# A unit of attention counted as three steps instead of two and a half in the order of interleaved expert rows

## The edit

One constant goes from 2.5 to 3. It enters `TICKS`, which goes from 234 to 244, and the share that each unit of attention of half 0 adds to the count. A product still counts one step.

```diff
     AT_FF1 = AT_OUT1 + KC
     PRODUCTS = AT_FF1 + N_FF
     UNITS_ALL = 2 * MEM_UNITS + SWA_UNITS
-    UNIT_SHARE = 2.5
+    UNIT_SHARE = 3
     TICKS = PRODUCTS + UNIT_SHARE * UNITS_ALL
```

## The computation

```python
def block(t):                        # 128 tokens; first block, experts
    ...
    a = jax.nn.gelu(jnp.einsum('tpkd,td->tpk', u[idx], t), approximate=False)
    return jnp.einsum('tpk,tpkd->td', (g * a), v[idx])
...
for i in range(DEPTH_2):             # second block, two layers
    h = rmsnorm(x, norm_mix[i])
    ...                              # layer 0: short convolution; layer 1: windowed attention
    y_mem = _mem_attention(q_mem, mk, mv)
    x = x + jnp.concatenate([y_tok, y_mem], axis=-1) @ w_out
    h = rmsnorm(x, norm_ffn[i])
    x = x + (jax.nn.silu(h @ w_gate[i]) * (h @ w_up[i])) @ w_down[i]
```

## Baseline

| | us |
|---|---|
| median of 3 runs | 2951.08 |
| lowest and highest | 2947.34 and 2961.06 |
| span of the profiled execution | 2795.5 |

### One profiled run, no edit

One profiled execution on the slowest core, in us unless ns is written; L12 is line 12 of the kernel. 1 busy time (PEld: TensorE's weight loads), 2 busy tenths in 40 slices (PEclk: granted clock), 3 DMA queues, 4 the chain that ended last, 5 costly groups with the idle time before them and its releaser, 6 DMA issues.

```text
span 2795.5 us, 43937 instructions
## 1 busy us (share of the span) xinstructions
PE 2315.5 (83%) x16544; PEld 1716.6 (61%) x16544; DVE 1932.2 (69%) x4249; ACT 959.6 (34%) x1666; POOL 1067.1 (38%) x1029
## 2 busy tenths in 40 slices
PE   7999989894555556665759889769999999999998
PEld 5788877464111111113748777527778899986998
DVE  3566876998766667767988777654445776665665
ACT  4555663211000000002224334334334654455544
POOL 0000002457777777777567655575650000000000
PEclk8999999997788889987869999879999999999999
DMA  7432126799999999999989999999996455541564
GB/s 302 150 139 79 47 84 245 292 361 410 409 409 409 409 409 409 409 409 342 355 297 404 408 408 409 389 375 368 408 408 212 139 178 189 186 168 58 178 190 143
DMA packets 225235, 810.36 MB, mean 290 GB/s; under 512 B 24704, under 2 KB 30720, under 8 KB 223232
## 3 DMA queue, kind: packets, MB, share of 16 engines
q0 software_dynamic: 147456, 536.94, 49.3%
q1 hardware_dynamic: 77568, 270.61, 27.0%
HBM read 805.35 MB, written 2.10 MB: 289 GB/s over the span
## 4 chain that ended last, share of the span: by engine, by line
PE 38%; DMA 23%; DVE 14%; issue 4%; POOL 2%; ACT 1%; SPq 0%; DVEq 0%; POOLq 0%; ACTq 0%
DMA pe_ring<-in_v,pe_vidx 12%; PE ps L1984 9%; PE ps L1985 9%; PE ps L1986 9%; DMA pe_ring<-in_u,pe_idx 7%; DVE pe_ring L2817 6%; PE ps L1924 5%; DVE la_w_lo L2865 3%; DMA pe_more<-in_u,pe_idx 1%; PE ps L2063 1%; PE ps L1879 1%; PE ps L704 1%; POOL pe_ring L1817 1%; POOL pe_ring L1811 1%; PE ps L2072 1%
## 5 line engine op out<-in xcount | busy, mean ns | idle before, releaser
L1984 PE MATMUL ps<-la_h_hi,la_w_hi 128*128 128x256 f32 x1856 | 533.3, 287 | 30.8 <-DVE la_w_lo L2865 21.0
L1811 POOL DMA_INDIRECT pe_ring<-in_u,pe_idx x419 | 446.6, 1066 | 286.6 <-DVE pe_dots L2817 135.8
L1924 PE MATMUL ps<-pe_ring,pe_spot 128*32 128x512 f32 x1616 | 396.3, 724 | 184.3 <-DMA pe_ring<-in_v,pe_vidx 162.3
L1985 PE MATMUL ps<-la_h_lo,la_w_hi 128*128 128x256 f32 x1856 | 525.9, 283 | 0.0
L1986 PE MATMUL ps<-la_h_hi,la_w_lo 128*128 128x256 f32 x1856 | 525.9, 283 | 0.0
L2865 DVE TENSOR_TENSOR la_w_lo<-la_w_raw,la_w_hi 128x1024 fp32r<-128x1024 f32 (+1 forms) x368 | 439.9, 1196 | 94.1 <-ACT la_w_hi L2441 93.1
L2441 ACT ACTIVATE la_w_hi<-la_w_raw 128x1024 fp32r<-128x1024 f32 (+1 forms) x368 | 379.7, 1034 | 324.0 <-DMA la_w_raw<-in_down 91.6
L1817 POOL DMA_INDIRECT pe_ring<-in_v,pe_vidx x404 | 418.8, 1037 | 172.2 <-issue 104.7
L1984 PEld LDWEIGHTS ps<-la_h_hi,la_w_hi 128*128 128x128 f32 x1856 | 356.9, 192 | 66.2 <-DVE la_w_lo L2865 35.8
L2817 DVE CUSTOM_DVE_ANT_0 pe_ring<-pe_ring,ps 128x1024 f32<-128x1024 f32 x249 | 297.7, 1218 | 119.2 <-DMA pe_ring<-in_u,pe_idx 115.7
L1985 PEld LDWEIGHTS ps<-la_h_lo,la_w_hi 128*128 128x128 f32 x1856 | 354.4, 191 | 0.4
(11 more groups left out here) (419 smaller groups left out, 3798.7 us busy)
## 6 DMA issues: line engine op xcount, KB each, us to landing
la_w_raw<-in_gate SPq DMA_DIRECT2D x88, 512.0 KB, 4.7
la_w_raw<-in_up SPq DMA_DIRECT2D x88, 512.0 KB, 4.3
la_w_raw<-in_down SPq DMA_DIRECT2D x64, 448.0 KB, 3.9
la_w_raw<-in_a_in SPq DMA_DIRECT2D x40, 512.0 KB, 6.7
wring<-in_w_in SPq DMA_DIRECT2D x32, 512.0 KB, 6.2
la_w_raw<-in_down SPq DMA_DIRECT2D x32, 512.0 KB, 3.8
wring<-in_wq SPq DMA_DIRECT2D x22, 512.0 KB, 7.3
xT<-in_w_mod_rows SPq DMA_DIRECT2D x8, 1024.0 KB, 4.9
```

The source lines that it names most:

```text
L1811: pool.indirect_dma_start(row(n), None, io["u"], bass.IndirectOffsetOnAxis(idx[:, t, j:j + 1], 0)).then_inc(land[GATHERS[n][0]], 16)
L1924: return pe.matmul(ps[PER * grp:PER * grp + PER, half, :], spot[:, j // TOKENS % 2, grp, lo:lo + PER], row(n)[:, half * 512:(half + 1) * 5 ...
L1984: pe.matmul(slot(n), parts_hi[:, n % SPLIT, i, :], hi[:, k, :], start=first, stop=False)
L1985: pe.matmul(slot(n), parts_hi[:, n % SPLIT, i, :], lo[:, k, :], start=False, stop=False)
```

## Expected

Transfers were taken to set the pace beside half 0, so what leaves one stage is paid in another: +1.5, -9.8, +10.4 and about -5 us sum to -2.9 us, giving 2948 us, between 2931 and 2964 us.

## Timing with the edit

New time over old: 1.0042, so close to no change.

| | us |
|---|---|
| before, median of 22 runs | 2950.9 |
| changed, median of 22 runs | 2966.55 |
| ratio of changed to before, 95% interval | 1.0042 [1.0027, 1.0057] |
| profiled execution of the changed kernel: device time, span | 2971.89, 2970.1 |

The change makes the kernel slower by 0.42%, 12 us by the ratio and 16 us by the medians; 2948 us were predicted, between 2931 and 2964. One of the 22 runs of the changed kernel, 3240.47 us at a granted clock of 0.707 where the others have 0.881 to 0.890, stays out of the ratio.

The account below looks back on a forecast made before the run.

Parts of the forecast that it names:

- first products and first attention: Start of half 0: 1.3 more rows worked off by the end of the first attention, in VectorE's stretch, +1.5 us.
- products between the attentions, 7.6 rows fewer: The 88 products between the two attentions: 7.6 fewer rows at 1.29 us of transfer each, -9.8 us.
- second attention, 12.1 rows more: Second attention: 15.6 us of added transfer, partly taken up by room in the stage, +10.4 us.
- products behind, 5.9 rows fewer: Products after the second attention: 5.9 fewer rows, 7.6 us if transfers bind, 2.7 us if TensorE does; about -5 us.
- its 135 us have room for 10.3 us at 408 GB/s. I take half of the room: Second attention: half of 10.3 us of room set against 15.6 us of added transfer, leaving +10.4 us.
- the middle of two prices: Products after the second attention: about -5 us, between 7.6 us if transfers bind and 2.7 us if TensorE does.
- The strongest way to the other side: Second attention bound by gathers at 377 GB/s: +16.8 us, products behind return only 2.7; about 2957 us, no separate chance.

## Review

### Why the prediction was wrong

The main cause: the change moves rows of experts from the products of half 0 (the first 256 tokens of the second block) into its two attentions, and while indirect gathers are in flight the second attention can't take more rows at the price of their transfer. In profiles of both kernels it took 127.5 us with 81.1 rows and 153.2 us with 93.2, 25.7 us more for 12.1 rows (2.1 us each), while a row (one gather, 512 KB) takes 1.29 us at 408 GB/s; in a kernel with 56.6 rows more there it was 1.66 us a row. What goes beyond the 15.6 us of transfer, 10.1 us, is matched in size by late hand-offs: a semaphore that one matmul of attention raises and the next one waits for arrives up to 8.5 us late. In these waits alone TensorE idled for 14.4 us of the stage before and for 27.5 us after, 13.1 us more. The test: with the gathers beside half 0 replaced by direct loads of the same number of bytes (128 rows in sequence instead of the chosen ones), these waits were gone, the stage took 103.6 us at two and a half steps and 117.4 us at three, and the kernels took 2921.86 and 2924.29 us. With the gathers the change costs 12 to 16 us; without them 2.4 us in the median, where anything from about -3 to +10 us fits the scatter of the runs.

Point by point, what was predicted and what profiles of the two kernels showed (gathers first, then direct loads; two and a half steps against three):

| term | predicted | gathers | direct loads |
|---|---|---|---|
| first products and first attention | +1.5 us | +5.0 | +3.1 |
| products between the attentions, 7.6 rows fewer | -9.8 us | -3.4 | -9.7 |
| second attention, 12.1 rows more | +10.4 us | +25.7 | +13.8 |
| products behind, 5.9 rows fewer | -5 us | -1.4 | -0.9 |
| half 0 | -2.9 us | +26.0 | +6.3 |

- The step that failed is "its 135 us have room for 10.3 us at 408 GB/s. I take half of the room". That was the term of the second attention, +10.4 us, and it measured +25.7. The second attention of the timed kind of execution has no such room: its rate fell from 360 to 324 GB/s when rows were added, while TensorE's waits for late semaphores grew from 14.4 to 27.5 us. The prediction took DMA idle time for room without asking what kept the transfers from it. With direct loads the stage ran at 401 and 407 GB/s and 12.1 rows cost 13.8 us: there was little room in that case either.
- That step rested on a profile whose span, 2795.5 us, lay 155 us under the timed runs. In that execution no semaphore was late (0 of 115 in the stage, which took 111.4 us). A second profile of the same kernel had 2942.3 us, 127.5 us in the stage and 26 late or unrecorded. The gap between the page's span and the times stood beside the profile and was not weighed. The 135 us were also not the attention alone: on that page it ran from 1785 to 1897 us, and the stretch read (1795 to 1930) takes in 33 us of products; of GpSimd's wait of 7.8 us that was read there, 0.3 us lie in the attention.
- The -9.8 us for 7.6 rows fewer between the attentions, at 1.29 us a row, was right for transfers alone: the direct loads gave -9.7. With gathers only 3.4 us came back: 7 us in the first 76 of the 88 products, while the other 12 took 4 us more; why is not shown.
- Behind the attention the middle of two prices was taken (-5). TensorE is busy for 159 of 160 us there, and 1.4 and 0.9 us came back: even the smaller of the two prices, 2.7 us, was more than that.
- In the first attention the 3.0 added rows cost 3.4 us in both pairs, as VectorE's work on them would (its busy time there grew by 3.4 and 3.6 us); its products, with 1.7 rows fewer, gave nothing back. The prediction counted only the 1.3 rows of difference.
- The strongest way to the other side, a second attention bound at its present rate, was priced at 2957 us. It was the right stage and too small: 1.39 us a row where 2.1 and 1.66 were measured.
- The measured +0.42% lies within the half per cent that had the chance of 0.67, but that is luck: it is the balance of terms of which the largest was missed by 15 us, and the forecast went the other way.

What stays open: what it is in an indirect gather that makes other engines' semaphores late, and why the first profiled execution, with the same gathers, had no late ones. The direct loads differ from the gathers in more than one way: they need no indices, read rows in sequence instead of scattered ones, and take GpSimd 0.52 us each instead of 1.09. Which of these counts was not tested, nor how much of the 23.9 us beyond TensorE's 14.4 us of waits is GpSimd's shorter issue. The trace also loses update records in the stretches where updates are late, and no run shows whether the recording itself has a part in the lateness; the time that the direct loads save (26.6 us in the medians) is that of the timed runs. The exact size is not settled either: one profile of each kernel gives 26 us for half 0, the timed runs 12 to 16 us, and the profiles with direct loads come from another chip than the second profile of the unchanged kernel; on the two chips the unchanged kernel took 2948.46 and 2946.83 us.

In the trace such a wait begins where the matmul ends. The Trainium skill, Perfetto Trace Analysis, section "Tensor Engine Instruction (MATMUL, LD_WEIGHTS)", says that a matmul's slice ends at an estimated time and that its semaphore's way to the other engines lies outside the slice. The trace agrees: the slice ends at 1990.20 us and the matmul that needs the update starts at 1994.78 us; with direct loads the same gap is 0.04 us.

### What to carry to other kernels

Lay a profile's span beside the timed runs before a rate is read from it; where they disagree by more than the runs scatter, take a second profile first. When work is moved between a stage of long products and a stage of short dependent steps, price it at what the receiving stage pays for one more unit: here 0.67 us a row on average from 36 to 81 rows and 1.66 us from 81 to 138; where between them the price bends was not measured. Low use of the transfers in a chain of hand-offs need not be room.

### What the runs showed of the hardware

In every profile but the first, while indirect gathers were in flight, semaphores raised by TensorE, VectorE and ScalarE were late in the trace or had no update recorded; where the next matmul shows the delay it was up to 8.47 us in the chain shown. With direct loads of 512 KB in their place, issued by the same engine, every update in half 0 stood within 1 us of its raise. Replacing 430 of the 1024 gathers, those beside half 0, took 0.78% off the kernel [0.9901, 0.9942], though the number of bytes was the same, and GpSimd's busy time in the second attention fell from 87.28 us (80 instructions) to 40.91 us (78). The Trainium skill, DMA: Bandwidth & Descriptors, section "SWDGE vs HWDGE vs iDMA", puts direct and indirect DMAs of GpSimd on one path, software descriptor generation. The profile agrees on the queue: its software queue carries 147456 packets and 536.94 MB in both kinds of kernel, so the queue alone isn't what makes the semaphores late. The row of DMA queues (packets, MB, share of the span) is the same line on the page of the changed kernel and on that of its twin with direct loads:

```profile
q0 software_dynamic: 147456, 536.94, 47.6%
```
